# A two-layer diffusion step on one core: one weight chunk earlier in the stream, row loads on 4 partitions, a later bias table, four left-over products in one visit

## The chip, the cores and the metric

The kernel runs on one core of a Trainium2 chip. A core has four engines that compute: TensorE (PE in the rows; its weight loads are PEld), VectorE (DVE), ScalarE (ACT) and GpSimd (POOL). SyncE (SP) issues transfers. Each engine takes its instructions in order, and engines meet through semaphores. The metric is device microseconds of one execution: the median of three runs before the change is 1600.64 us (1600.35 to 1601.16).

## The reference

Two layers work on 384 tokens: 128 context tokens and 256 latent ones. A layer is a token mixer and a channel mixer, each between normalisations that a conditioning vector shifts, scales and gates. The channel mixer is a dense SwiGLU in layer 0 and a top-2-of-8 expert SwiGLU in layer 1.

```python
mod = silu(cvec) @ w_ada[l] + b_ada[l]        # six vectors of 1024: shift, scale, gate, twice
h = rms_norm(x, norm_g[l, 0]) * (1 + sc_m) + sh_m
q, k, v, u, vm, bg, cg, hx = split(h @ w_in[l])
bias = rpb[:, dr_i, dc_i]                     # neighbourhood attention: learned per head, by offset
s_loc = where(valid, q . kl * scale + bias, -1e30)
o = softmax([s_loc, q . k_ctx * scale]) . [vl, v_ctx]
y = concat(o, chunk_gating_mlp(u, vm), short_gated_conv(bg, cg, hx)) @ w_out[l]
x = x + gt_m * rms_norm(y, norm_g[l, 1])
h = rms_norm(x, norm_g[l, 2]) * (1 + sc_f) + sh_f
f = swiglu(h) if l == 0 else sum(gate_e * swiglu_e(h) for e in top 2 of 8)
x = x + gt_f * rms_norm(f, norm_g[l, 3])
```

## The kernel before

*The stream of weights.* All weights come as 375 chunks of 1 MB, 128 x 2048 in f32, in one fixed order (`stream()`, `PLACE` gives a chunk's number). SP loads them, each in two transfers of 512 KB (L541), into a ring of six slots, `raw`. Before it loads chunk n it waits on `s_pe` until TensorE has counted chunk n - 6 as done. Layer 0 begins with the eight modulation chunks ("ada") of the first four half vectors (`HEAD = 4`), then come the eleven projection chunks ("win") in the order `WIN_SEQ`, with a pair of modulation chunks behind each of the first six; the output projection, the dense layer and the eight experts of 33 chunks each follow. The activations `x` are loaded by SP after five chunks (`X_AFTER`).

*Three products for one.* Other than modulation, a chunk is split before use: ScalarE copies it rounded into one of three `whi` buffers (L747), VectorE writes the remainder `wlo` over the raw chunk (L1078), and TensorE makes three products of each 128 x 128 piece, hi*hi, lo*hi and hi*lo (L1584 to L1586). Activations are split the same way into `xhi` and `xlo` (L1154, L1156). Modulation chunks are used raw (L1626), in plain f32; a product in plain f32 stands as two records in the trace. The functions `upto(n)` on ScalarE and VectorE put the splits into the stream, in line with everything else that these engines do.

*The head.* TensorE makes a modulation pair; VectorE adds the bias row (`ada`, L1117; the row comes from GpSimd's `brow`, one DMA that repeats 512 numbers over 128 partitions); TensorE turns the row into columns (`ada_turn`, L1606), with filler products (`warm`, L1596) behind. It also transposes the normalised tokens (`turn_x`, L1649). ScalarE scales and shifts the transposed tiles (L781, L782), VectorE splits them, and the first projection chunk's products begin at L1584.

*The bias table.* VectorE repeats the 112 rows of `rpb` 64 times into `f`, GpSimd writes this 896 KB table to DRAM (`rpb_rows`), and once TensorE has counted the fourth projection chunk GpSimd reads it back in 16 skewed transfers (`bias_rows`, L624). VectorE adds the window mask (`masked_bias`, L1345) behind projection chunk number 6 of the sequence. Then the softmax units (`soft`, L1359 to L1369) run: units 0 to 3 attend to the context's own keys and need no bias, the units from 4 on (`N_OWN`) do, and each hands scaled scores on to ScalarE.

*The experts.* An expert has a shape that the routing decides at run time, and the kernel branches to one of four programs: one, two or three tiles of 128 tokens, or one tile and 32 left-over rows ("quarter"). In the quarter program the left-over rows are products of raw chunks in plain f32 (`rest`, L2087), placed in the main stream after every second chunk: chunks 0 and 1 through their split halves (`rest_split`), then two at a time. A `rest` reads a chunk from `raw` before VectorE writes its remainder over it, so VectorE's split of that chunk waits for it. `between` does the same among the down products, and `gathered` there fetches the next expert's rows in turned form.

Of the kernel before, what the change touches and what calls it, by code (L numbers as in the profile page):

```python
# [13 lines left out]
P = 128  # L14
NT = 3
# [31 lines left out]
X_AFTER = 5  # L47
# [22 lines left out]
def stream():  # L70

    out = [("ada", 0, j) for j in range(2 * HEAD)]
    for l in range(DEPTH):
        for p, w in enumerate(WIN_SEQ):
            out.append(("win", l, w))
            for i in ADA_AFTER[l].get(p, []):
                out += [("ada", l, 2 * i + h) for h in range(2)]
# [22 lines left out]
def after(n):  # L100

    return next((m for m in HALVED if m > n), HALVED[-1])

# [11 lines left out]
def build(nc, x_prompt, x_sample, cache_k, cache_v, c, c_ctx, w_ada, b_ada, norm_g, w_in, w_out, rpb,  # L115
          g_v, w_s, b_s, w_conv, w_ffn_gu, w_ffn_d, w_router, w_moe_gu, w_moe_d,
          y_prompt, y_sample, new_k, new_v, h_rows, y_rows, rpb_rows, gate_rows):
    with ExitStack() as ctx:
# [57 lines left out]
        pr = at("pr", 0, [P, NT, D_IN])  # L176
        qT = at("qT", 33792, [P, 4, NT * P])
# [219 lines left out]
        def turn_banks(s):  # L397

            if s == 0:
                return list(range(KT))  # L400
# [11 lines left out]
        def ada_bank(l, i):  # L412

            return 6 if (l, i) in ADA_IN_FFN else 5 + i % 2
# [120 lines left out]
        def _(sp):  # L535
            def load(n):
                if n >= RING:
                    sp.wait_ge(s_pe, n - RING + 1)
# [19 lines left out]
        def _(pool):  # L558
# [7 lines left out]
            def brow(l, i):  # L566
                if ADA_B * l + i >= 2:
                    pool.wait_ge(s_modr, ADA_B * l + i - 1)
                pool.dma_start(brow_of[:, i % 2, :],  # L569
                               bass.AP(b_ada.tensor, b_ada[l, 512 * i:512 * i + 512].offset, [[P, 4], [0, 32], [1, P]])  # L570
                               ).then_inc(s_brow[i % 2], 16)

            def norm_row(l, j):
# [3 lines left out]
                for h in range(2):  # L577
                    pool.dma_start(grow[:, h, :], bass.AP(norm_g.tensor, norm_g[l, j, 512 * h:512 * h + 512].offset,
                                                          [[P, 4], [0, 32], [1, P]])).then_inc(s_gb, 16)

            brow(0, 0)
# [22 lines left out]
            def shift_rows(l):  # L604
# [10 lines left out]
            pool.wait_ge(s_rep, 1)  # L615
            pool.dma_start(rpb_rows.rearrange("l r q j -> (l r) (q j)"),
                           f[0:7 * NH * DEPTH, 0:2, :].rearrange("p t n -> p (t n)")).then_inc(s_rows, 16)

# [10 lines left out]
            for l in range(DEPTH):  # L629
# [12 lines left out]
                else:  # L642
# [5 lines left out]
                    pool.wait_ge(s_tr, KT)  # L648
                pool.dma_start(gvb[:, :], bass.AP(g_v.tensor, g_v[l].offset, [[0, P], [1, D_CM]])
# [12 lines left out]
                if l == 0:  # L662
                    for i in range(6, MIXER):
                        brow(l, i)
                    pool.wait_ge(s_pe, PLACE["win", 0, WIN_SEQ[3]] + 1)
# [71 lines left out]
        def _(act):  # L737
# [3 lines left out]
            def split(n):  # L741
# [3 lines left out]
                if m >= SPL:  # L745
                    act.wait_ge(s_pe, HALVED[m - SPL] + 1)
# [15 lines left out]
            def norm(s, l, half, n_next):  # L762
# [5 lines left out]
                if s == 0:  # L768
                    act.wait_ge(s_x, 32)
                    act.wait_ge(s_const, N_CONST)  # L770
# [112 lines left out]
            def expert(T, quarter, e):  # L883
# [3 lines left out]
                def silu(b):  # L887
# [10 lines left out]
                    if quarter:  # L898
                        w = rest_width(b)
# [1361 lines left out]
```

## Time and profile before

| what | before |
|---|---|
| median of three runs | 1600.64 us |
| the profiled execution | 1607.02 us |
| its span, first to last instruction | 1605.2 us |
| TensorE busy | 1526.6 us, 95% |
| weight loads, VectorE, ScalarE, GpSimd busy | 77%, 63%, 54%, 11% |
| mean granted TensorE clock | 0.987 |
| chain that ended last, by engine | PE 88%, DVE 4%, DMA 3%, ACT 2% |
| bytes read and written in DRAM | 422.65 MB and 22.45 MB |

Times inside the trace count from the span's start. TensorE is busy for 95% of the span, and three lines, L1584 to L1586, hold 77% of it in the chain that ended last. The 5% where it is not busy stand in a few places: the slices at the start of the span, one slice at 120 us, the expert boundaries and the end.

### The profile page before, as it was taken

The numbers are of one execution on the slowest core, as the hardware profiler recorded it, in microseconds if no ns is written. First come the engines' busy times: TensorE is split into PE (matmuls) and PEld (weight loads), VectorE is DVE, ScalarE is ACT, GpSimd is POOL, SyncE is SP. The second block draws the span as 40 slices with busy tenths as digits, with TensorE's granted clock in tenths as the row PEclk, the third lists the DMA queues.
The fourth block names the chain that finished last, engine by engine and source line by source line (L and its number), as shares of the span: only waits on it lengthen the run. The fifth ranks groups of instructions, "written<-read, shape, count | busy, mean of one in ns | idle before, by whom it ended". The sixth has DMA issues, their size and how long they took to land.

```text
span 1605.2 us, 26359 instructions
## 1 busy us (share of the span) xinstructions
PE 1526.6 (95%) x11100; PEld 1240.8 (77%) x11100; DVE 1016.7 (63%) x935; ACT 865.0 (54%) x874; POOL 169.3 (11%) x175
## 2 busy tenths in 40 slices
PE   3989999999999999998999999999999989999993
PEld 3767777888888788787888888888888878777872
DVE  1425664333323554567988889888888966765665
ACT  1525543232222554546777777777777755554553
POOL 3120000000000310013002030300303010002001
PEclk8999999999999999999999999999999999999997
DMA  9994254777666573145999999999999988778882
GB/s 304 332 276 149 83 156 132 226 221 250 214 213 261 144 250 117 56 152 205 380 367 384 379 375 387 369 381 374 384 374 379 388 299 274 265 266 283 273 284 95
DMA packets 216658, 429.33 MB, mean 267 GB/s; under 512 B 23346, under 2 KB 64370, under 8 KB 215904
## 3 DMA queue, kind: packets, MB, share of 16 engines
q1 hardware_dynamic: 200448, 397.99, 71.1%
q0 software_dynamic: 14272, 22.66, 4.9%
q10 hardware_dynamic: 1808, 6.86, 1.1%
q8 instruction: 92, 1.51, 0.4%
q14 instruction: 38, 0.31, 0.1%
HBM read 422.65 MB, written 22.45 MB: 277 GB/s over the span
## 4 chain that ended last, share of the span: by engine, by line
PE 88%; DVE 4%; DMA 3%; ACT 2%; issue 1%; SPq 1%; ACTq 0%; POOL 0%; DVEq 0%; POOLq 0%
PE ps L1584 26%; PE ps L1586 25%; PE ps L1585 25%; PE ps L2087 3%; PE ps L1626 2%; DMA raw<-in_w_in_dram 2%; PE ps L2120 1%; PE ps L2054 1%; DMA raw<-in_w_ada_dram 1%; ACT whi L747 1%; DVE wlo L1078 1%; PE ps L1772 1%; DVE x L1176 1%; PE ps L1756 1%; PE ps L1741 1%
## 5 line engine op out<-in xcount | busy, mean ns | idle before, releaser
L1078 DVE TENSOR_TENSOR wlo<-raw,whi 128x2048 fp32r<-128x2048 f32 x327 | 745.8, 2290 | 343.0 <-ACT whi L747 249.7
L747 ACT ACTIVATE whi<-raw 128x2048 fp32r<-128x2048 f32 x327 | 626.4, 1918 | 470.1 <-PE ps L1586 233.0
L1584 PE MATMUL ps<-whi,xhi 128*128 128x512 f32 (+1 forms) x1352 | 536.6, 397 | 5.2 <-DVE xlo L1156 3.4
L1586 PE MATMUL ps<-whi,xlo 128*128 128x512 f32 (+1 forms) x1352 | 523.3, 387 | 0.0
L1585 PE MATMUL ps<-wlo,xhi 128*128 128x512 f32 (+1 forms) x1352 | 523.1, 387 | 0.0
L1584 PEld LDWEIGHTS ps<-whi,xhi 128*128 128x128 f32 x1352 | 255.0, 189 | 63.6 <-issue 9.7
L1586 PEld LDWEIGHTS ps<-whi,xlo 128*128 128x128 f32 x1352 | 254.8, 188 | 52.9
L1585 PEld LDWEIGHTS ps<-wlo,xhi 128*128 128x128 f32 x1352 | 255.2, 189 | 47.2
L1584 PE MATMUL ps<-whi,hhi 128*128 128x512 f32 x484 | 192.8, 398 | 0.0
L1586 PE MATMUL ps<-whi,hlo 128*128 128x512 f32 x484 | 188.9, 390 | 0.0
L1585 PE MATMUL ps<-wlo,hhi 128*128 128x512 f32 x484 | 188.6, 390 | 0.0
L1584 PEld LDWEIGHTS ps<-whi,hhi 128*128 128x128 f32 x484 | 90.9, 188 | 21.0 <-issue 3.3
L1586 PEld LDWEIGHTS ps<-whi,hlo 128*128 128x128 f32 x484 | 90.8, 188 | 19.6
L721 POOL DMA_INDIRECT y_rows<-f,lidx x24 | 35.7, 1489 | 655.1 <-ACT f L937 479.6
L1585 PEld LDWEIGHTS ps<-wlo,hhi 128*128 128x128 f32 x484 | 91.0, 188 | 17.7
L1626 PE MATMUL ps<-raw,cS 128*32 128x128 f32 x1536 | 51.4, 288 | 24.6 <-DMA raw<-in_w_ada_dram 24.6
L1626 PEld LDWEIGHTS ps<-raw,cS 128*32 128x32 f32 x1536 | 43.3, 115 | 33.9 <-issue 22.9
L1117 DVE TENSOR_TENSOR mrow<-ps,brow_of 128x128 f32<-128x128 f32 x16 | 4.7, 292 | 73.5 <-PE ps L1626 73.5
L569 POOL DMA_DIRECT2D brow_of<-in_b_ada_dram x24 | 16.8, 700 | 305.2 <-DVE mrow L1117 158.0
L696 POOL DMA_INDIRECT hx<-h_rows,lidx x21 | 44.3, 2110 | 9.3 <-issue 6.1
L996 ACT ACTIVATE pr<-ps 128x512 f32<-128x512 f32 (+1 forms) x36 | 19.9, 557 | 41.4 <-PE ps L1586 41.3
L907 ACT ACTIVATE hhi<-ps 128x512 fp32r<-128x512 f32 (+1 forms) x48 | 26.4, 550 | 27.2 <-PE ps L2054 13.6
(231 smaller groups left out, 1054.6 us busy)
## 6 DMA issues: line engine op xcount, KB each, us to landing
raw<-in_w_moe_gu_dram SPq DMA_DIRECT2D x352, 512.0 KB, 5.7
raw<-in_w_moe_d_dram SPq DMA_DIRECT2D x176, 512.0 KB, 5.1
raw<-in_w_ada_dram SPq DMA_DIRECT2D x96, 512.0 KB, 6.2
raw<-in_w_in_dram SPq DMA_DIRECT2D x44, 512.0 KB, 5.2
raw<-in_w_ffn_gu_dram SPq DMA_DIRECT2D x44, 512.0 KB, 7.2
raw<-in_w_ffn_d_dram SPq DMA_DIRECT2D x22, 512.0 KB, 6.3
raw<-in_w_out_dram SPq DMA_DIRECT2D x16, 512.0 KB, 4.2
bias<-rpb_rows POOLq DMA_DIRECT2D x32, 96.0 KB, 6.4
```

The lines of the kernel that those rows point to most:

```text
L569: pool.dma_start(brow_of[:, i % 2, :], bass.AP(b_ada.tensor, b_ada[l, 512 * i:512 * i + 512].offset, [[P, 4], [0, 32], [1, P]])).then_inc( ...
L696: pool.indirect_dma_start(out=hx[:, i, :], out_offset=None, in_=h_rows[:, :], in_offset=bass.IndirectOffsetOnAxis(ap=lidx[:, e, i:i + 1], ...
L721: pool.indirect_dma_start(out=y_rows[:, :], out_offset=bass.IndirectOffsetOnAxis(ap=lidx[:, e, i:i + 1], axis=0), in_=f[:, i, :], in_offse ...
L747: act.activation(whi[m % SPL][:, :], raw[n % RING][:, :], ACT.Copy).then_inc(s_hi, 1)
L907: act.activation(hhi[:, kts.start:kts.stop, 0:P * T], ps[:, bank, 0:P * T * len(kts)].rearrange("p (k n) -> p k n", k=len(kts)), ACT.Copy) ...
L996: act.activation(pr[:, t, 512 * b:512 * b + width], ps[:, t, 0:width], ACT.Copy).then_inc(s_pr, 1)
L1078: dve.tensor_tensor(wlo[n % RING][:, :], raw[n % RING][:, :], whi[NTH[n] % SPL][:, :].bitcast(F32), ALU.subtract).then_inc(s_lo, 1)
L1584: pe.matmul(out, a_hi, w_hi, start=start, stop=False)
L1585: pe.matmul(out, a_hi, w_lo, start=False, stop=False)
L1586: return pe.matmul(out, a_lo, w_hi, start=False, stop=stop)
L1626: ins = pe.matmul(ps[32 * j:32 * j + 32, bank, 0:P], cS[:, 4 * h + k, :], w[:, k, P * j:P * j + P], start=(h == 0 and k == 0), stop=(h == ...
L2087: ins = pe.matmul(o, xsum[:, kt, P:P + QUARTER], m, start=(kt == 0 and i == 0), stop=(kt == KT - 1 and i == len(weights) - 1))
```

## The change

Seven edits go together.

1. **Stream.** The first projection chunk moves ahead of the last two modulation chunks, and `x` is loaded after four chunks instead of five. TensorE still uses that chunk after the pair, so `s_pe` counts in another order than the stream's; `done(n)` translates.
2. **Head on TensorE, VectorE and ScalarE.** The first seven transposes go ahead of the last modulation pair, the last pair's outputs use other columns of their bank, fillers stand on both sides of the last column product, VectorE splits the first projection chunk before the last row add, and ScalarE fetches the square-root table earlier.
3. **Row loads.** `brow` and `grow` are loaded on partitions 0, 32, 64, 96 and on 1, 33, 65, 97, by two DMAs; the rest of the tiles is set to zero at the start.
4. **The repeated bias table** has a tile of its own, and its write to DRAM moves from the head to behind the last transpose of the head, in front of the layer's other small loads on GpSimd. ScalarE waits for that write at the second projection chunk, before it fills the space again.
5. **Bias reads** wait for the sixth projection chunk instead of the fourth.
6. **Mask** of layer 0: from behind projection chunk number 6 to in front of softmax unit 4.
7. **Quarter experts.** `visit` makes four left-over chunks in a row, after every fourth chunk; the left-over rows' own preparation (`more`) and the split halves come after the first and the second chunk; ScalarE's first silu of left-over rows waits for `s_rest`.

The core of the diff, edits 1 to 3:

```diff
-X_AFTER = 5
+X_AFTER = 4
...
     out = [("ada", 0, j) for j in range(2 * HEAD)]
+    out.insert(2 * HEAD - 2, ("win", 0, WIN_SEQ[0]))
     for l in range(DEPTH):
         for p, w in enumerate(WIN_SEQ):
-            out.append(("win", l, w))
+            if l or p:
+                out.append(("win", l, w))
...
+def done(n):
+
+    first = PLACE["win", 0, WIN_SEQ[0]]
+    return first + 3 if n == first else n if first < n <= first + 2 else n + 1
...
             def load(n):
                 if n >= RING:
-                    sp.wait_ge(s_pe, n - RING + 1)
+                    sp.wait_ge(s_pe, done(n - RING))
...
-                pool.dma_start(brow_of[:, i % 2, :],
-                               bass.AP(b_ada.tensor, b_ada[l, 512 * i:512 * i + 512].offset, [[P, 4], [0, 32], [1, P]])
-                               ).then_inc(s_brow[i % 2], 16)
+                for g in range(2):
+                    pool.dma_start(brow_of[g:P:32, i % 2, :],
+                                   b_ada[l, 512 * i:512 * i + 512].rearrange("(j n) -> j n", j=4)
+                                   ).then_inc(s_brow[i % 2], 16)
...
             for i in range(HEAD):
                 ada(0, i)
-                if i == 2:
+                if i == HEAD - 3:
                     scaled(0, 0, 0)
+                if i == HEAD - 2:
+                    upto(PLACE["win", 0, WIN_SEQ[0]])
             mod_columns(0, 0)
-            upto(PLACE["win", 0, WIN_SEQ[0]])
```

Edits 4 to 6:

```diff
-            pool.wait_ge(s_rep, 1)
-            pool.dma_start(rpb_rows.rearrange("l r q j -> (l r) (q j)"),
-                           f[0:7 * NH * DEPTH, 0:2, :].rearrange("p t n -> p (t n)")).then_inc(s_rows, 16)
...
                     pool.wait_ge(s_tr, KT)
+                    pool.wait_ge(s_rep, 1)
+                    pool.dma_start(rpb_rows.rearrange("l r q j -> (l r) (q j)"),
+                                   repeated[0:7 * NH * DEPTH, :]).then_inc(s_rows, 16)
...
-                    pool.wait_ge(s_pe, PLACE["win", 0, WIN_SEQ[3]] + 1)
+                    pool.wait_ge(s_pe, PLACE["win", 0, WIN_SEQ[5]] + 1)
                     bias_rows(l)
...
                         for u in units_at(j, 0):
+                            if u == N_OWN and l == 0:
+                                masked_bias(l)
                             if u == N_OWN:
                                 dve.wait_ge(s_bias, l + 1)
...
-                    if p == (3 if l else 6):
+                    if p == 3 and l:
                         masked_bias(l)
```

Edit 7:

```diff
+                def visit(c):
+                    for i in range(4):
+                        rest(c + i)
...
-                    if quarter and q % 2 == 0:
-                        rest(N_GU + q + 2)
-                        rest(N_GU + q + 3)
+                    if quarter and (N_GU + q) % 4 == 0:
+                        visit(N_GU + q + 2)
...
-                more(T, quarter, e)
+                if not quarter:
+                    more(T, quarter, e)
                 for c in range(N_GU):
                     ins = gate_up_chunk(c)
                     if quarter and c == 0:
-                        rest_split(0)
+                        more(T, quarter, e)
+                        continue
+                    if quarter and c == 1:
+                        pe_done(rest_split(0))
                         ins = rest_split(1)
                     pe_done(ins)
-                    if quarter and c % 2 == 0:
-                        rest(c + 2)
-                        rest(c + 3)
+                    if quarter and c == 1:
+                        visit(2)
+                    if quarter and c and c % 4 == 0:
+                        visit(c + 2)
```

TensorE's order at the end of the head, before: `raw0` and `raw1` are the slots of the last modulation pair, `sel,mrow` the column product, `ident,f` the transposes, `whi0,xhi` the first projection product.

```order
L1626 MATMUL ps<-raw0,cS_68 32x128 x16
L1626 MATMUL ps<-raw1,cS_68 32x128 x16
L1606 MATMUL ps<-sel,mrow 128x8
L1649 MATMUL ps<-ident,f 128x128 x15
L1606 MATMUL ps<-sel,mrow 128x8
L1649 MATMUL ps<-ident,f 128x128 x9
L1584 MATMUL ps<-whi0,xhi 128x512
```

After, the transposes of the first seven tiles and the column product of the third row stand ahead of the pair (now in slots 1 and 2), and fillers, `ident` alone, stand around the last column product:

```order
L1665 MATMUL ps<-ident,f 128x128 x12
L1623 MATMUL ps<-sel,mrow 128x8
L1665 MATMUL ps<-ident,f 128x128 x9
L1613 MATMUL ps<-ident 128x128 x6
L1642 MATMUL ps<-raw1,cS_69 32x128 x16
L1642 MATMUL ps<-raw2,cS_69 32x128 x16
L1613 MATMUL ps<-ident 128x128 x3
L1623 MATMUL ps<-sel,mrow 128x8
L1613 MATMUL ps<-ident 128x128 x8
L1665 MATMUL ps<-ident,f 128x128 x3
L1601 MATMUL ps<-whi0,xhi 128x512
```

What moved: 21 of the 24 transposes are now ahead of the last modulation pair, and between the pair and the first projection product stand one column product, eleven fillers and three transposes.

VectorE's order around the mask of layer 0, before: L1345 adds `win_mask`, and L1359 to L1369 are the first softmax unit, three rows:

```order
L1078 TENSOR_TENSOR wlo_53<-raw,whi 128x2048 [waits s_hi]
L1339 COPY kc<-ps 128x384 [waits s_qk]
L1345 TENSOR_TENSOR bias<-bias,win_mask 128x3072 [waits s_const,s_ld0_0]
L1359 TENSOR_SCALAR f<-ps 128x2x128 [waits s_sc]
L1368 TENSOR_REDUCE nm<-f 128x2 [waits s_dv]
L1369 TENSOR_SCALAR nm<-nm 128x2 [waits s_dv]
```

After, the place in front of unit 4, whose first two rows are L1379 and L1382; L1374 to L1384 are unit 3, and `wlo_54` is the split of a chunk:

```order
L1374 TENSOR_SCALAR f<-ps 128x2x128 [waits s_sc]
L1383 TENSOR_REDUCE nm<-f 128x2 [waits s_dv]
L1384 TENSOR_SCALAR nm<-nm 128x2 [waits s_dv]
L1096 TENSOR_TENSOR wlo_54<-raw,whi 128x2048 [waits s_hi]
L1360 TENSOR_TENSOR bias<-bias,win_mask 128x3072 [waits s_const,s_ld0_0]
L1379 SCALAR_TENSOR_TENSOR f<-ps,bias 128x2x256 [waits s_pt,s_sc,s_bias]
L1382 TENSOR_SCALAR f<-ps 128x2x128
```

What moved: the mask has left its place in front of unit 0 and stands between the split of a chunk and the first row of unit 4, which waits for it through `s_bias`.

TensorE's order at a visit in the gate and up chunks of a quarter expert, before (`raw,xsum` are the left-over products, the others the main ones):

```order
L1584 MATMUL ps<-whi,xhi 128x512
L1585 MATMUL ps<-wlo_54,xhi 128x512
L1586 MATMUL ps<-whi,xlo 128x512
L2087 MATMUL ps<-raw,xsum 32x128 x32
L1584 MATMUL ps<-whi,xhi 128x512
L1585 MATMUL ps<-wlo_49,xhi 128x512
```

and after:

```order
L1601 MATMUL ps<-whi,xhi 128x512
L1602 MATMUL ps<-wlo_50,xhi 128x512
L1603 MATMUL ps<-whi,xlo 128x512
L2105 MATMUL ps<-raw,xsum 32x128 x64
L1601 MATMUL ps<-whi,xhi 128x512
L1602 MATMUL ps<-wlo_51,xhi 128x512
```

What moved: a visit is 64 products of four chunks where it was 32 of two, and it comes after every fourth chunk's main products.

## Rows read from the trace of the kernel before

**Rows 1.** The DMA row of the slices, page part 2: tenths of busy time in 40 slices.
```profile
DMA  9994254777666573145999999999999988778882
```

**Rows 2.** Timeline of the head: start us, us, engine, line, operation, count, [idle before <-releaser].
```profile
39.96 1.95 PE L1626 MATMUL ps<-raw,cS 128*32 128x128 f32 x64
...
41.98 0.29 DVE L1117 TENSOR_TENSOR mrow<-ps,brow_of 128x128 f32<-128x128 f32 x1 [2.31 <-PE ps L1626]
...
43.28 1.91 ACT L747 ACTIVATE whi<-raw 128x2048 fp32r<-128x2048 f32 x1 [6.65 <-DMA raw<-in_w_in_dram]
...
43.76 0.29 PE L1606 MATMUL ps<-sel,mrow 128*128 128x8 f32 x2
...
45.23 2.29 DVE L1078 TENSOR_TENSOR wlo<-raw,whi 128x2048 fp32r<-128x2048 f32 x1 [0.82 <-ACT whi L747]
...
45.44 0.56 ACT L782 ACTIVATE hf<-ps,modc 128x256 f32<-128x256 f32 x1
...
47.44 0.35 DVE L1154 CAST xhi<-hf 128x384 fp32r<-128x384 f32 x1
...
48.53 0.47 PE L1584 MATMUL ps<-whi,xhi 128*128 128x512 f32 x1 [3.45 <-DVE xlo L1156]
```

**Rows 3.** Windows: stretch, length, each engine's busy us, granted clock, DMA share, GB/s.
```profile
10.80:43.30 32.50, 18.70 (x297) 15.70 (x298) 3.64 (x10) 5.41 (x11) 4.80 (x7) 0.84 1.05 363
...
121.60:125.30 3.70, 3.70 (x11) 2.93 (x10) 0.77 (x2) 0.24 (x1) 0.00 (x0) 0.50 0.03 10
```

**Rows 4.** DMA issues, 0 to 140 us: operation, count, KB each, us from issue to landing.
```profile
rpb_rows<-f POOLq DMA_DIRECT2D x1, 896.0 KB, 7.5
brow_of<-in_b_ada_dram POOLq DMA_DIRECT2D x10, 64.0 KB, 6.6
```

**Rows 5.** Timeline of the second and third w_in chunk.
```profile
54.78 1.92 ACT L747 ACTIVATE whi<-raw 128x2048 fp32r<-128x2048 f32 x1 [3.15 <-DMA raw<-in_w_in_dram]
...
59.02 0.99 SPq L541 DMA_DIRECT2D raw<-in_w_in_dram  x2
...
60.80 0.50 PE L1584 MATMUL ps<-whi,xhi 128*128 128x512 f32 x1
```

**Rows 6.** Timeline 96 to 121 us: the bias reads, and what waits behind them.
```profile
96.07 10.32 POOL L624 DMA_DIRECT2D bias<-rpb_rows  x16
...
104.71 23.57 SPq L541 DMA_DIRECT2D raw<-in_w_in_dram  x10
...
117.58 1.91 ACT L747 ACTIVATE whi<-raw 128x2048 fp32r<-128x2048 f32 x1 [16.15 <-DMA raw<-in_w_in_dram]
...
120.41 0.90 PE L1722 MATMUL ps<-ident,pr 128*128 128x128 f32 x3 [7.26 <-ACT qT L950]
```

**Rows 7.** Timeline of VectorE 140 to 152 us: the mask and the fifth softmax unit.
```profile
140.74 3.35 DVE L1345 TENSOR_TENSOR bias<-bias,win_mask 128x3072 f32<-128x3072 f32 x1
...
150.92 0.69 DVE L1364 SCALAR_TENSOR_TENSOR f<-ps,bias 128x512 f32<-128x512 f32 x1 [0.69 <-PE ps L1753]
```

**Rows 8.** Timeline of the seventh expert's start: ScalarE's cadence, split and left-over products, two visits.
```profile
1303.04 1.92 ACT L747 ACTIVATE whi<-raw 128x2048 fp32r<-128x2048 f32 x1 [0.80 <-PE ps L1586]
...
1305.76 1.92 ACT L747 ACTIVATE whi<-raw 128x2048 fp32r<-128x2048 f32 x1 [0.80 <-PE ps L1586]
...
1314.03 0.42 PE L2087 MATMUL ps<-whi,xsum 128*32 128x128 f32 x8
...
1320.86 2.00 PE L2087 MATMUL ps<-raw,xsum 128*32 128x128 f32 x62
...
1328.45 1.95 PE L2087 MATMUL ps<-raw,xsum 128*32 128x128 f32 x64
...
1330.34 0.50 PE L1584 MATMUL ps<-whi,xhi 128*128 128x512 f32 x1
...
1336.00 1.96 PE L2087 MATMUL ps<-raw,xsum 128*32 128x128 f32 x64
```

**Rows 9.** DMA issues, 1320 to 1400 us.
```profile
raw<-in_w_moe_gu_dram SPq DMA_DIRECT2D x32, 512.0 KB, 4.4
```

## What was predicted before the changed kernel ran

> **What bounds the kernel now.** I read the row of slices first: the DMA digits stand at 9 over the first three slices, fall to 2 to 7 for most of the first half, and are 9 again from slice 20 to 33 [rows 1]. So the kernel starts bound by transfers, runs its middle on TensorE, and has both busy in the experts. A gain therefore counts only where TensorE itself stands still, and there are three such places in the reach of this change. The timeline of the head shows the first: TensorE finishes the last modulation pair at 41.9, but its first projection product starts at 48.53, since the first w_in chunk lands last, at 43.28, and ScalarE (1.91) and VectorE (2.29) split it before VectorE touches the activations [rows 2]. The second is a wait of 7.26 us at 120.41 on a ScalarE copy. ScalarE sits in order behind a w_in chunk that it had waited 16.15 us for; just before, GpSimd had issued the bias reads, 10.32 us from 96.07 [rows 6]. The third is in the last two experts, the only ones with left-over rows: each visit to the left-over products interrupts the main stream [rows 8].
>
> **The change part by part.** Durations are of the profiled execution: span 1605.2, own time 1607.02, which is 6.4 above the median 1600.64; the sum is taken off both alike.
>
> *Head.* The two last modulation chunks now land after the w_in chunk, so its split is done early. The table write (896 KB) leaves the head, and seven row loads of 64 KB shrink to a few KB [rows 4]: 1.38 MB, at 363 GB/s of the stretch [rows 3] 3.8 us. The last of the same chunks so lands near 43.28 - 3.8 = 39.5. From there: half of the 1.95 us of modulation products, 0.98; the row add, 0.29; from the column product to the end of the first normalised tile on ScalarE, 43.76 to 46.00, 2.24; its split to the first product, 47.44 to 48.53, 1.09: 4.6 [rows 2]. First product at 44.1, 4.4 earlier. The eight warm products laid before the last transpose are covered by this chain; if TensorE still ran at 1.2 GHz they would take some 4 us and cost 2. What is late next is the second w_in chunk: ready at 54.78, used at 60.80 [rows 5]. The table write still precedes it, so it gains only 1 to 3 us, and after 4.2 of splitting (1.92 and 2.29) it serves at 55.3 to 58; TensorE would come to it at 55 to 56.5. I take 56.6: **-4.2** (ends -2 and -6). SP's following loads now wait for the end of the first projection chunk: its three loads go out together near 54, where before the second of them went out at 59.02 [rows 5]. That lands the third at the time it did, covered by 8 us of products.
>
> *Row loads on 4 partitions, memsets.* Two DMAs per row instead of one, and two memsets on GpSimd. A row is asked for a pair ahead, so nothing waits: 0 (ends -0.5 and +1).
>
> *Bias table.* The 16 reads now wait for the sixth projection chunk instead of the fourth, and the chunk that ScalarE waited for loads undisturbed. Asked for at 104.7 and landing at 117.58, it took 12.9; a load's half lands 4.4 after its issue where traffic is lighter [rows 9], a whole one some 5.5 after. Then ScalarE copies at 112.9 in these times, and TensorE arrives at 113.2: the 7.26 fall to 0.3, -7.0. TensorE's clock stood at half, 1.2 GHz, for 121.6 to 125.3, following that idle stretch [rows 3]; without it half of 3.7 is not lost, and the six transposes ahead of it gain 0.4: -2.2. Together **-9.2** (ends -5, if half the wait stays, and -9.7).
>
> *Mask on the bias.* Its 3.35 us on VectorE moves from in front of unit 0 to in front of unit 4 of the softmax. The idle 0.69 before unit 4 covers a part, so 2.66 at most is new [rows 7]. Units 0 to 3 start earlier by the freed time only as far as their scores are there; I take 0.7 of it, and unit 4 starts 2.0 later. Behind it stand the other bias units, and TensorE has the products of another chunk for perhaps 0.4 of that: **+1.6** (ends 0 and +3).
>
> *Left-overs, per expert.* From visit to visit, 7.55 us; TensorE does 24 main products in 5.66 of that, where ScalarE's cadence in an expert without left-overs is 2.72 a chunk, 5.44 for two [rows 8]. So a visit costs 0.22 outside itself, and with the start and end of its own run I take 0.37 (ends 0.22 and 0.5). Two chunks a visit make 16 visits, four make 8: 8 x 0.37 x 2 experts = -5.9. Against it: a chunk is loaded into its slot when the chunk six before is done. The fourth of a visit is so asked for one chunk (2.72) and three left-overs (2.8, from 1.89 for two) before it is read, 5.5, less the tail of a product, 5.2. A load takes 0.5 until its second issue [rows 5] and 4.4 [rows 9], 4.9, and more in a row of four: I take 0.4 per visit, six visits, two experts, +4.4 (ends 0 and +18). In the first of the two the gathering of the last expert's rows crosses such visits; I price that as three left-overs more, +2.6. The third piece: the 128 records of split products at an expert's start took 6.83 us, 1314.03 to 1320.86, where 64 later ones take 1.89 [rows 8]: 3 us were issue gaps behind the branch into the expert. A chunk of 2.72 now runs ahead of them and hides 2.2 of it, twice: -4.4 (ends 0 and -5.4). Sum **-3.3** (ends -9 and +15).
>
> The Trainium skill (Runtime: NRT & Kernel Launch, "Instruction fetch mechanics") says that a taken branch outside the fetched window stalls until its page is fetched. By that the gap belongs to the branch and work laid between covers it, -4.4; if instead any long run of cheap products outran the fetch, the term would be 0. The visits of the trace show no gap, so the first is taken.
>
> Sum: -4.2 - 9.2 + 1.6 - 3.3 = -15.1. 1607.0 - 15.1 = 1591.9 under the profiler, 1585.5 as a median.
>
> **The rivals.**
> *The bias reads only move their harm.* They now start with the ninth, tenth and following weight loads, and ScalarE waits in order for the ninth chunk at the start of the eighth. For it: their issues alone ran from 96.07 to 106.4, and the load beside them took 12.9 [rows 6]. Against: that chunk has about 12 us from its issue to that place, and TensorE has three chunk slices before it needs ScalarE. It would give back 7.3 and part of the clock, 8 us: 1593.5.
> The Trainium skill (DMA: Bandwidth & Descriptors, "Queues, rings and completion order") has each DMA engine take turns, packet by packet, between the queues that have work. By this rule the reads take the same share from whatever loads run beside them, and the wait would go over to the ninth chunk, 1593.5; what the trace shows of the sixth chunk agrees with the share, and only the longer lead speaks against the price.
>
> *The head gains nothing lasting.* Transfers bind until the third w_in chunk, and its place in the stream is the same. For it: DMA at 9 to slice 3. Against: 1.4 MB leave the way or come later than the last modulation chunk. The -4.2 fall away: 1589.7.
>
> *The visits starve: slower.* In the last two experts the fourth left-over of each visit waits for its load. The price is (load time - 5.2) for 12 visits; at 6.6 it is 17 against the 10.3 that the visits and the gaps save, and the total is -15.1 + 10: 1595.5. From 7.1 on it eats everything that the head and the bias give, 22 in all, and at 8.0 it costs 34 and the kernel stands near 1612. For it: transfers run at 9 there. Against: a load's half takes 4.4 in this stretch, and the queue empties between bursts.
>
> *The reorder changes no critical step* (the copy at 120.41 waits for something else): only the experts' -3.3 and part of the head remain, 1595.
>
> **Chances.** Forecast 0.58; bias reads move their harm 0.13; head lost 0.14; visits starve to 1595 or so 0.07, to slower 0.04; no critical step 0.04. The forecast's own range is 1580 to 1591. The range of 8 in 10 reaches to the bias and head cases and, below, to visits that never wait: 1577 to 1595. The median of this kernel spreads by about 0.05%, and 0.2%, 3.2 us, is about what can be told from no change: faster 0.93, same 0.03, slower 0.04.
>
> **What would show it.** The first projection product near 44 and the second chunk's near 56.6 with the clock at full; the wait at the copy under 1 us, near 110 in the new times, and no half clock there; a wait of 1 to 2 us on VectorE before the score product of unit 5; visits of some 3.7 us every 15, with waits on raw of some tenths before their fourth quarter; the issue gaps at the start of the last two experts down to under 1 us. It would be wrong if a ScalarE wait for w_in of over 10 us stands before the ninth chunk, or if TensorE waits over 1 us for raw at most visits.

## The result, and the profile after

The changed kernel takes 1596.41 us in the median of eight runs (1592.98 to 1598.47), the kernel before 1600.88 on the same chip. The ratio is 0.9971, 95% interval 0.9960 to 0.9981: 4.6 us faster (3.0 to 6.4), where 15.1 were forecast, and above the range's upper end of 1595.

The page of after: TensorE's busy tenths, the DMA tenths, and the chain by engine.

```profile
PE   5999999999999999999999999999999999999993
DMA  9885325667665572246999999999999987788772
...
PE 85%; DMA 6%; DVE 5%; ACT 2%; SPq 1%; issue 1%; ACTq 0%; POOL 0%; DVEq 0%; POOLq 0%
```

The middle is fuller than it was: no slice of TensorE after the first stands below 9 until the last. But the chain holds 6% of DMA where it had 3%: waits for transfers have come in somewhere.

The head of after (start, us, engine, line; L1601 answers to L1584, L1642 to L1626, L760 to L747):

```profile
31.65 1.91 ACT L760 ACTIVATE whi<-raw 128x2048 fp32r<-128x2048 f32 x1 [4.08 <-DMA raw<-in_w_in_dram]
...
38.58 1.95 PE L1642 MATMUL ps<-raw,cS 128*32 128x128 f32 x64
...
40.60 0.29 DVE L1133 TENSOR_TENSOR mrow<-ps,brow_of 128x128 f32<-128x128 f32 x1 [4.71 <-PE ps L1642]
...
42.86 0.36 DVE L1168 CAST xhi<-hf 128x384 fp32r<-128x384 f32 x1 [0.98 <-ACT hf L796]
...
43.96 0.47 PE L1601 MATMUL ps<-whi,xhi 128*128 128x512 f32 x1 [0.23 <-DVE xlo L1170]
...
48.27 2.01 ACT L760 ACTIVATE whi<-raw 128x2048 fp32r<-128x2048 f32 x1
...
50.31 2.29 DVE L1096 TENSOR_TENSOR wlo<-raw,whi 128x2048 fp32r<-128x2048 f32 x1
...
55.01 0.50 PE L1601 MATMUL ps<-whi,xhi 128*128 128x512 f32 x1
...
69.57 0.50 PE L1601 MATMUL ps<-whi,xhi 128*128 128x512 f32 x1 [1.35 <-DVE wlo L1096]
```

The first w_in chunk is split from 31.65, before TensorE makes the last modulation pair at 38.58; in [rows 2] it came at 43.28, after it. The first product starts at 43.96 instead of 48.53, the second chunk's at 55.01 instead of 60.80 [rows 5]. The third chunk's products wait 1.35 for their split. The second chunk itself is no longer late: ScalarE copies it at 48.27 without a wait and VectorE has split it by 52.60, 2.4 before TensorE comes to it.

The sixth chunk and the mask in after; then the stretch of the sixth chunk by windows (length, busy of each engine, granted clock):

```profile
106.22 1.92 ACT L760 ACTIVATE whi<-raw 128x2048 fp32r<-128x2048 f32 x1 [10.36 <-DMA raw<-in_w_in_dram]
...
109.06 0.88 PE L1740 MATMUL ps<-ident,pr 128*128 128x128 f32 x6
...
136.22 3.35 DVE L1360 TENSOR_TENSOR bias<-bias,win_mask 128x3072 f32<-128x3072 f32 x1
...
141.87 0.92 PE L1759 MATMUL ps<-kc,qT 64*128 64x384 f32 x4 [2.40 <-DVE nm L1384]
```

```profile
108.00:112.00 4.00, 3.91 (x21) 3.02 (x20) 2.76 (x2) 2.10 (x5) 0.00 (x0) 1.00 0.72 232
```

TensorE no longer waits at the place where [rows 6] have 7.26 (here 109.06), and the clock stays at 2.4 GHz (1.00). In their place stands a wait of 2.40 for softmax unit 4, which VectorE starts only when the mask is done; at the mask's old place this wait was 0.5.

The waits of TensorE on raw chunks in the last two experts of after (total, times, longest), and then the two places in the eighth expert where most of it stands:

```profile
PE ps L2105 <- DMA raw<-in_w_moe_gu_dram: 4.7, 7, 1.6
...
PE ps L2138 <- DMA raw<-in_w_moe_d_dram: 3.7, 3, 2.4
```

```profile
1440.35 1.03 POOL L723 DMA_INDIRECT hx<-y_rows,near  x1 [3.18 <-issue]
...
1453.92 1.08 PE L2105 MATMUL ps<-raw,xsum 128*32 128x128 f32 x32 [0.66 <-DMA raw<-in_w_moe_gu_dram]
...
1456.59 1.08 PE L2105 MATMUL ps<-raw,xsum 128*32 128x128 f32 x32 [1.59 <-DMA raw<-in_w_moe_gu_dram]
...
1524.97 0.99 POOL L723 DMA_INDIRECT xlo<-y_rows,near  x1 [79.10 <-PE ps L1603]
...
1536.39 1.07 PE L2138 MATMUL ps<-raw,hsum 128*32 128x256 f32 x16 [0.85 <-DMA raw<-in_w_moe_d_dram]
1539.88 1.22 PE L2138 MATMUL ps<-raw,hsum 128*32 128x256 f32 x16 [2.43 <-DMA raw<-in_w_moe_d_dram]
```

8.4 us in all. 5.53 of them stand in the two visits that start some 5 us after the last of three gatherings of earlier experts' rows by GpSimd (L723; the first of each three is shown).

### The profile page after: what moved, and what is told of

It reads as the page before. It is cut to its first block, busy times and chain, and to the rows that moved or that the text cites. A ratio compares the mean times of both kernels' runs of the same rounds, so it can differ in the third digit from the quotient of the medians.

```text
span 1594.2 us, 26456 instructions
## 1 busy us (share of the span) xinstructions
PE 1526.3 (96%) x11134; PEld 1245.8 (78%) x11134; DVE 1017.8 (64%) x935; ACT 865.9 (54%) x875; POOL 176.6 (11%) x201
## 4 chain that ended last, share of the span: by engine, by line
PE 85%; DMA 6%; DVE 5%; ACT 2%; SPq 1%; issue 1%; ACTq 0%; POOL 0%; DVEq 0%; POOLq 0%
PE ps L1601 25%; PE ps L1603 24%; PE ps L1602 24%; DMA raw<-in_w_moe_gu_dram 3%; PE ps L1642 2%; PE ps L2105 2%; DMA raw<-in_w_moe_d_dram 1%; PE ps L2072 1%; DMA raw<-in_w_ada_dram 1%; SPq L552 1%; DMA raw<-in_w_in_dram 1%; DVE wlo L1096 1%; ACT whi L760 1%; PE ps L1790 1%; DVE x L1190 1%; PE ps L2138 1%
## 5 line engine op out<-in xcount | busy, mean ns | idle before, releaser
L760 ACT ACTIVATE whi<-raw 128x2048 fp32r<-128x2048 f32 x327 | 626.6, 1919 | 463.4 <-PE ps L1603 244.5
L1601 PE MATMUL ps<-whi,xhi 128*128 128x512 f32 (+1 forms) x1352 | 534.3, 395 | 4.9 <-DVE wlo L1096 1.6
L1601 PEld LDWEIGHTS ps<-whi,xhi 128*128 128x128 f32 x1352 | 254.0, 188 | 62.5 <-issue 8.1
L1601 PE MATMUL ps<-whi,hhi 128*128 128x512 f32 x484 | 192.9, 399 | 0.0
L1601 PEld LDWEIGHTS ps<-whi,hhi 128*128 128x128 f32 x484 | 91.3, 189 | 19.3 <-issue 1.0
L1642 PE MATMUL ps<-raw,cS 128*32 128x128 f32 x1536 | 52.6, 292 | 16.7 <-DMA raw<-in_w_ada_dram 16.7
L1642 PEld LDWEIGHTS ps<-raw,cS 128*32 128x32 f32 x1536 | 44.0, 117 | 26.1 <-issue 12.1
L581 POOL DMA_DIRECT2D brow_of<-in_b_ada_dram x48 | 27.4, 576 | 293.2 <-DVE mrow L1133 149.7
L2105 PE MATMUL ps<-raw,xsum 128*32 128x128 f32 x1280 | 39.0, 274 | 4.8 <-DMA raw<-in_w_moe_gu_dram 4.7
L2105 PEld LDWEIGHTS ps<-raw,xsum 128*32 128x32 f32 x1280 | 34.1, 110 | 10.1 <-DMA raw<-in_w_moe_gu_dram 7.2
```

What stands on the lines that cost most here:

```text
L581: pool.dma_start(brow_of[g:P:32, i % 2, :], b_ada[l, 512 * i:512 * i + 512].rearrange("(j n) -> j n", j=4)).then_inc(s_brow[i % 2], 16)
L760: act.activation(whi[m % SPL][:, :], raw[n % RING][:, :], ACT.Copy).then_inc(s_hi, 1)
L1601: pe.matmul(out, a_hi, w_hi, start=start, stop=False)
L1642: ins = pe.matmul(ada_out(l, i)[32 * j:32 * j + 32, :], cS[:, 4 * h + k, :], w[:, k, P * j:P * j + P], start=(h == 0 and k == 0), stop=(h ...
L2105: ins = pe.matmul(o, xsum[:, kt, P:P + QUARTER], m, start=(kt == 0 and i == 0), stop=(kt == KT - 1 and i == len(weights) - 1))
```

## The experiments

Each was timed against the kernel before on the same chip; differences in us are the ratio times 1600.

**The kernel before, again.** No edit.

> The kernel before, profiled a second time. The first profiled execution took 1607.02 us against a median of 1600.88, and from the two traces the change takes 11.0 us off the span, but only 4.5 off the median. Theory 1: the 7.26 us wait of TensorE behind the bias reads, and the half clock after it, were longer in that one execution than they usually are; the second profile then has an own time near 1601 and this wait at 1 to 3 us, with the rest of the trace alike within 1 us. Theory 2 (rival): the wait is there in every execution, 7 us again, and the 6 us of surplus stand elsewhere in the first trace, in the head or in the experts, or are spread over it.

Ratio 1.0000 (0.9991 to 1.0008), profiled own time 1601.68. The wait at the sixth chunk is there again, so theory 1 fell:

```profile
120.51 1.54 PE L1722 MATMUL ps<-ident,pr 128*128 128x128 f32 x6 [7.17 <-ACT qT L950]
```

Until the seventh expert the two traces lie within about 2 us of each other (0.6 at the end of that stretch). The surplus of the first profile is at the start of the last two experts. The first split product and the first raw visit behind the split ones, second profile:

```profile
1314.58 0.43 PE L2087 MATMUL ps<-whi,xsum 128*32 128x128 f32 x8
...
1318.10 1.93 PE L2087 MATMUL ps<-raw,xsum 128*32 128x128 f32 x64
...
1446.15 0.43 PE L2087 MATMUL ps<-whi,xsum 128*32 128x128 f32 x8 [0.16 <-DVE xsum L1218]
...
1449.67 1.93 PE L2087 MATMUL ps<-raw,xsum 128*32 128x128 f32 x64
```

The eighth expert in the first profile, which the prediction did not show:

```profile
1448.99 0.43 PE L2087 MATMUL ps<-whi,xsum 128*32 128x128 f32 x8 [0.16 <-DVE xsum L1218]
...
1455.00 1.99 PE L2087 MATMUL ps<-raw,xsum 128*32 128x128 f32 x64
```

The split products take 3.52 in both experts here, against 6.83 [rows 8] and 6.01 in the first profile: 5.8 us that this execution does not have, near the 5.3 by which it is ahead at the end. "Issue gaps" of that size stand in no other trace of these runs. Smaller ones do: 0.41 and 1.14 at the start of the seventh expert with edit 7 undone, 1.14 there with edits 1 to 4 alone (both below).

**Edit 7 undone.**

```diff
...
-                    if quarter and (N_GU + q) % 4 == 0:
-                        visit(N_GU + q + 2)
+                    if quarter and q % 2 == 0:
+                        rest(N_GU + q + 2)
+                        rest(N_GU + q + 3)
...
-                if not quarter:
-                    more(T, quarter, e)
+                more(T, quarter, e)
...
```

> The changed kernel with edit 7 undone (left-overs in pairs, preparation and split halves as before). The trace of after shows about 3 us gained in the seventh expert and 6 lost in the eighth, where TensorE waits for the chunks of a visit that are loaded beside gathered rows. Theory 1 (the visits lose in sum): 1593.5, 3 faster than the changed kernel. Theory 2 (the loss in the eighth expert is of that execution alone, the visits gain 3 to 6 as predicted): 1599.5 to 1602.

1590.21 (1589.59 to 1590.97), ratio 0.9938 (0.9926 to 0.9951): 9.9 faster than before, where the changed kernel gains 4.6. Edit 7 costs some 5 to 6 us. In its trace TensorE waits for no raw chunk in the eighth expert, although GpSimd gathers the same rows there. What a visit saves can be read from ScalarE's splits at the same phase, four chunks apart, first in this kernel and then in the changed one:

```profile
1350.22 1.92 ACT L760 ACTIVATE whi<-raw 128x2048 fp32r<-128x2048 f32 x1 [2.92 <-PE ps L1601]
...
1365.90 1.92 ACT L760 ACTIVATE whi<-raw 128x2048 fp32r<-128x2048 f32 x1 [2.92 <-PE ps L1601]
```

```profile
1349.51 1.92 ACT L760 ACTIVATE whi<-raw 128x2048 fp32r<-128x2048 f32 x1 [0.80 <-PE ps L1603]
...
1365.10 1.92 ACT L760 ACTIVATE whi<-raw 128x2048 fp32r<-128x2048 f32 x1 [0.80 <-PE ps L1603]
```

15.68 with two visits, 15.59 with one: 0.09 for a visit that is left out.

**Bias reads at the fourth chunk again**, in the changed kernel.

```diff
-                    pool.wait_ge(s_pe, PLACE["win", 0, WIN_SEQ[5]] + 1)
+                    pool.wait_ge(s_pe, PLACE["win", 0, WIN_SEQ[3]] + 1)
```

> The changed kernel with the bias reads waiting for the fourth projection chunk again. Theory 1 (the later reads save the wait that the first trace of before shows): 9 us slower than the changed kernel, 1605, with a wait of TensorE of some 7 us on a ScalarE copy behind the sixth chunk. Theory 2 (in usual executions the reads hold up that chunk by little): 1597 to 1599, with a wait of 1 to 3 us.

1605.01, ratio 1.0033 (1.0023 to 1.0044), slower than the changed kernel by 8.6 (medians) to 9.9 (ratios): theory 1. Its runs spread from 1600.5 to 1607.1; the profiled one, the lowest, shows a wait of 5.5 at that place.

**Visits of four in the seventh expert only.**

```diff
-                    if quarter and (N_GU + q) % 4 == 0:
+                    if quarter and e == NE - 1 and q % 2 == 0:
+                        rest(N_GU + q + 2)
+                        rest(N_GU + q + 3)
+                    if quarter and e < NE - 1 and (N_GU + q) % 4 == 0:
                         visit(N_GU + q + 2)
...
-                    if quarter and c == 1:
+                    if quarter and e == NE - 1 and c:
+                        if c == 1:
+                            rest(2)
+                            rest(3)
+                        elif c % 2 == 0:
+                            rest(c + 2)
+                            rest(c + 3)
+                    elif quarter and c == 1:
                         visit(2)
-                    if quarter and c and c % 4 == 0:
+                    elif quarter and c and c % 4 == 0:
                         visit(c + 2)
```

> The changed kernel with visits of four in the seventh expert only; in the eighth two left-over chunks at a time, the split halves after its second chunk as changed. Theory 1 (the visits of four lose some 6 us in the eighth expert): 1590.5 to 1592. Theory 2 (the time is lost there in any case, to loads beside the gathered rows): 1595 to 1597, with the waits on raw now in front of the pairs or in front of ScalarE.

1590.89, ratio 0.9944 (0.9929 to 0.9959): theory 1. The loss is in the eighth expert. In the seventh no gain of the visits is seen, since the kernel without any is at 1590.21; but this run keeps edit 7's start of the experts, which costs pairs 1.70 in the eighth (below), so a gain of that size could hide in it.

**Edit 5 alone**, in the kernel before.

```diff
-                    pool.wait_ge(s_pe, PLACE["win", 0, WIN_SEQ[3]] + 1)
+                    pool.wait_ge(s_pe, PLACE["win", 0, WIN_SEQ[5]] + 1)
```

> The kernel before with edit 5 alone: the bias reads wait for the sixth projection chunk instead of the fourth. Theory 1 (the reads hold up the sixth chunk in every execution; the second profile of before shows the wait again): 7 to 9 us faster than before, 1591 to 1593, with TensorE's wait on ScalarE's copy under 1 us and the clock full after it; up to 2 less if the mask then waits for the reads. Theory 2 (the 8.6 us that the early reads cost in the changed kernel come from what else was changed around them, the table written later above all): under 3 us faster, 1597 or more.

1600.77, ratio 1.0007 (0.9998 to 1.0016): nothing. Theory 1 fell; theory 2 has the number, but not the cause that it puts first, since the table is written at its old place here. The trace gains the wait and gives it back (waits in brackets; the last line is a window, its clock the number behind the engines):

```profile
108.78 1.92 ACT L747 ACTIVATE whi<-raw 128x2048 fp32r<-128x2048 f32 x1 [8.37 <-DMA raw<-in_w_in_dram]
...
138.29 3.36 DVE L1345 TENSOR_TENSOR bias<-bias,win_mask 128x3072 f32<-128x3072 f32 x1 [8.08 <-DMA bias<-rpb_rows]
...
142.69 0.80 PE L1739 MATMUL ps<-kc,qT 64*128 64x128 f32 x4 [8.09 <-DVE nm L1369]
```

```profile
140.00:150.00 10.00, 7.12 (x30) 5.00 (x31) 7.59 (x15) 4.55 (x19) 0.00 (x0) 0.65 0.04 9
```

The sixth chunk is split at 108.78 instead of 117.58 [rows 6], but at its old place the mask waits 8.08 for the late reads, softmax units 0 to 3 behind it wait although they need no bias, and TensorE stands for 8.09; the clock falls there too.

**Edits 5 and 6**, in the kernel before.

```diff
-                    pool.wait_ge(s_pe, PLACE["win", 0, WIN_SEQ[3]] + 1)
+                    pool.wait_ge(s_pe, PLACE["win", 0, WIN_SEQ[5]] + 1)
...
                         for u in units_at(j, 0):
+                            if u == N_OWN and l == 0:
+                                masked_bias(l)
...
-                    if p == (3 if l else 6):
+                    if p == 3 and l:
                         masked_bias(l)
```

> The kernel before with edits 5 and 6 together: later bias reads, and the mask in front of softmax unit 4. Alone, edit 5 gained 10.9 us up to the seventh projection chunk and gave 9.6 back at the mask, which waited for the reads. Theory 1 (the two edits need each other): 8 to 9 us faster than before, 1591, what the first wait costs less some 2 for the mask. Theory 2 (the later reads hold up whatever comes, the output projection's loads next): 0 to 4 faster, 1596 or more.

1593.80, ratio 0.9962 (0.9949 to 0.9976): 6.1 faster (3.8 to 8.2), of theory 1's kind and less than it says. The trace shows the 2.4 behind the mask:

```profile
145.94 1.65 PE L1743 MATMUL ps<-kc,qT 64*128 64x384 f32 x4 [2.40 <-DVE nm L1369]
```

In this execution TensorE ran at half clock behind that wait (0.50 from 145.90 to 148.90), in the changed kernel it did not (1.00 from 141 to 145). The eleven products behind it took about 1.4 us longer for that, which is part of what theory 1 has too much. So the mask's move is not only a price: it is what lets the later reads pay.

**Edits 1 to 4 alone**: edit 7 undone as above, and 5 and 6 as well.

```diff
-                    pool.wait_ge(s_pe, PLACE["win", 0, WIN_SEQ[5]] + 1)
+                    pool.wait_ge(s_pe, PLACE["win", 0, WIN_SEQ[3]] + 1)
...
-                            if u == N_OWN and l == 0:
-                                masked_bias(l)
...
-                    if p == 3 and l:
+                    if p == (3 if l else 6):
                         masked_bias(l)
```

> The changed kernel with edits 5, 6 and 7 undone: what is left are the stream, the head's order, the row loads and the table's place. Theory 1 (the 5.8 us that TensorE is ahead at the second projection chunk stay): 1594 to 1595. Theory 2 (the bias reads at their old place, with the table written later, give part of it back by a longer wait at the sixth chunk): 1596.5 to 1599, with more than 9 us between TensorE's end and ScalarE's copy there.

1595.82, ratio 0.9977 (0.9968 to 0.9986): 3.7 faster (2.2 to 5.1), between the two theories. The wait at the sixth chunk is 6.84, not over 9. With the 6.1 of edits 5 and 6 it makes 9.8, the 9.9 of all six: the two parts add up. Which of edits 1, 2 and 4 gives what was not taken apart; edit 3 is, below.

**The second gathering later**, in the changed kernel.

```diff
-                        pool.wait_ge(s_pe, PLACE["exp", NE - 1, N_GU - 1] + 1)
+                        pool.wait_ge(s_pe, PLACE["exp", NE - 1, N_GU + 4] + 1)
```

> The changed kernel with the second round of gathered rows in the eighth expert waiting for the fifth down chunk instead of the last gate and up chunk. Theory 1 (these gathers beside the loads of a visit cost the 5 us at chunks 26 to 29 of that expert): 4 to 5 us faster than the changed kernel, 1591.5 to 1592.5, and the waits of TensorE on raw there under 0.5 us. Theory 2 (they slow whatever visit comes next, or the end of the expert then waits for the rows): within 1.5 of the changed kernel, 1595 to 1598.

1592.73 (1587.45 to 1595.95), ratio 0.9956 (0.9942 to 0.9970): 2.4 faster than the changed kernel by the ratios, 3.7 by the medians. In the trace the second place is gone and the first stays, TensorE's waits in the eighth expert being

```profile
PE ps L2105 <- DMA raw<-in_w_moe_gu_dram: 4.0, 4, 2.9
```

and no line for L2138. The 512 KB loads issued from 1524 to 1532 us take 3.9 us in the median to land, where they took 6.9 in the changed kernel beside the gathering. The mechanism is theory 1's, its gain somewhat smaller; the runs spread over 8.5 us and the two intervals overlap, so the size is not sharp. The first place was not moved in any run; that it has the same cause is argued from its position, and from the 7.5 us that loads issued from 1440 to 1447 take there.

Together with the run without edit 7: pairs beside the same gatherings leave no wait, and a visit of four without the gathering leaves none. At this place it took both.

**Pairs, with the new start of the expert.**

```diff
-                    if quarter and (N_GU + q) % 4 == 0:
-                        visit(N_GU + q + 2)
+                    if quarter and q % 2 == 0:
+                        rest(N_GU + q + 2)
+                        rest(N_GU + q + 3)
...
                     if quarter and c == 1:
-                        visit(2)
-                    if quarter and c and c % 4 == 0:
-                        visit(c + 2)
+                        rest(2)
+                        rest(3)
+                    if quarter and c and c % 2 == 0:
+                        rest(c + 2)
+                        rest(c + 3)
```

> The changed kernel with left-overs in pairs in both experts, but their preparation and split halves still behind the first and second chunk. Theory 1 (the issue gaps at the start of these experts, 3 us each, stood only in the first profiled execution of before, so there is nothing to hide): 1589 to 1591.5, as with edit 7 undone, 1590.2. Theory 2 (the gaps are there often and the chunk ahead hides them): 1585 to 1587.5.

1592.73 (1591.21 to 1596.16), ratio 0.9967 (0.9954 to 0.9979): not faster than with all of edit 7 undone but slower, by 2.5 (medians) to 4.6 (ratios). Theory 2 fell, and the order costs something that theory 1 did not say. Behind the split halves the next chunk's products wait, in both experts:

```profile
1310.91 0.47 PE L1601 MATMUL ps<-whi,xhi 128*128 128x512 f32 x1 [1.70 <-DVE wlo L1096]
```

Two of 1.70 are 3.4. ScalarE's buffers are held until the split halves are done: its next copies start at 1305.85, after an idle 3.14 that ended with left-over products. So the next split is late. A visit of four hides it (the changed kernel has no such wait), a pair does not.

**The mask in four pieces**, edit 7 undone.

```diff
-                dve.tensor_tensor(bias[:, :, :].rearrange("p h (m k) -> p (h m) k", k=GW),
...
+                for h in ([at] if at is not None else range(0, NH, 2)):
+                    dve.tensor_tensor(bias[:, h:h + 2, :].rearrange("p h (m k) -> p (h m) k", k=GW),
...
-                            if u == N_OWN and l == 0:
-                                masked_bias(l)
...
+                            if u >= N_OWN and l == 0:
+                                if UNITS[u][1] not in [h for _, h in UNITS[N_OWN:u]]:
+                                    masked_bias(l, UNITS[u][1])
...
```

> Edit 7 undone, and the mask of layer 0 in four pieces of 128x768, each in front of the first softmax unit that reads it, instead of 3.35 us in front of unit 4. Theory 1 (TensorE waits 2.4 us for that unit in the trace of this kernel, and VectorE idles before the later ones): 2 us faster than with edit 7 undone, 1588. Theory 2 (the time is taken by the pieces later, or TensorE's wait there is covered): 1589.5 to 1591.

1587.40 (1586.36 to 1589.75), ratio 0.9927 (0.9914 to 0.9939): theory 1, and by its median the fastest version, 11.7 faster than before and some 7 to 9 faster than the changed kernel. The first piece:

```profile
134.90 0.95 DVE L1359 TENSOR_TENSOR bias<-bias,win_mask 128x768 f32<-128x768 f32 x1
```

It takes 0.95 where the whole took 3.35, and TensorE's wait of 2.4 behind it is gone.

**Edit 3 undone as well**, in that version.

```diff
-                for g in range(2):
-                    pool.dma_start(brow_of[g:P:32, i % 2, :],
-                                   b_ada[l, 512 * i:512 * i + 512].rearrange("(j n) -> j n", j=4)
...
+                pool.dma_start(brow_of[:, i % 2, :],
+                               bass.AP(b_ada.tensor, b_ada[l, 512 * i:512 * i + 512].offset, [[P, 4], [0, 32], [1, P]])
...
```

> The kernel with edit 7 undone and the mask in four pieces, with edit 3 undone as well: bias and gain rows again repeated over 128 partitions by the transfer, no zeroing of the tiles. Theory 1 (nothing waits for these rows): 1587 to 1588.5, as with edit 3. Theory 2 (the seven row loads of 64 KB hold up the chunks of the head, some 1.2 us at the rate of that stretch, or an add of VectorE waits for a row): 1588.6 to 1590.

1591.63 (1589.34 to 1591.79), ratio 0.9943 (0.9930 to 0.9957): 2.6 (ratios) to 4.2 (medians) slower. Theory 2 in kind, at two to three times its size. One modulation wait and the first split, with the rows repeated and then on 4 partitions:

```profile
29.95 1.93 PE L1640 MATMUL ps<-raw,cS 128*32 128x128 f32 x32 [7.21 <-DMA raw<-in_w_ada_dram]
...
35.14 1.91 ACT L757 ACTIVATE whi<-raw 128x2048 fp32r<-128x2048 f32 x1 [5.77 <-DMA raw<-in_w_in_dram]
```

```profile
26.04 1.94 PE L1643 MATMUL ps<-raw,cS 128*32 128x128 f32 x32 [3.06 <-DMA raw<-in_w_ada_dram]
...
31.42 1.91 ACT L760 ACTIVATE whi<-raw 128x2048 fp32r<-128x2048 f32 x1 [4.01 <-DMA raw<-in_w_in_dram]
```

The first chunk is there 3.72 earlier without the repeated rows; in the other traces with rows on 4 partitions it is split between 31.27 and 31.65. From 26 to 28 us the DMA engines are busy throughout in both, but move 260 GB/s with the repeated rows and 376 without. So theory 1's "nothing waits for these rows" misses that the weight chunks wait beside them.

## Why the prediction was wrong

The sum was -11.8 for the head, the bias and the mask, and -3.3 for the experts. The first part measured -9.9, the second about +5.3.

*Head.* The first product was forecast at 44.1 and seen at 43.96, and -4.2 stand against -3.7 measured alone. Three steps missed. The second chunk was to be split at 55.3 to 58 and to hold TensorE until 56.6; it was split by 52.60 and held nothing, and 55.01 is when TensorE came to it, as the 55 to 56.5 given for that say. The third chunk was said to be covered, and waits 1.35. And row loads were booked with 1.3 us of transfer (448 KB of the 1.38 MB) and nothing else; repeated rows cost 2.6 to 4.2, which would be most of the head.

*Bias.* The wait went from 7.26 to nothing and the clock stayed at 2.4 GHz, as forecast. The rival in which the reads take the time from a later chunk did not come about: TensorE waits for no w_in chunk behind them. With the mask, -7.6 forecast, -6.1 measured.

*Mask.* Priced at +1.6, it shows as a wait of 2.4 where 0.5 stood. The price was near, the meaning was missed: without it the reads at the sixth chunk gain nothing, since the mask in front of unit 0 takes up the wait. I asked what the mask's new place costs, not what its old place would have cost once the reads were late.

*Experts.* The step that failed: 8.6 of the 10.5 us between forecast and result. Its three terms:
- Visits, -5.9 at 0.37 each. They save 0.09 each, 1.4 for 16. The 0.22 of [rows 8] compared a visit's period with the cadence of another expert, and 0.15 was put on top without a row.
- Loads, +4.4 and +2.6 (0.4 for twelve visits is 4.8, not the 4.4 that the sum has). The trace of after has 8.4. The size was near, the place wrong: 5.53 stand in the two visits behind gathered rows, where the prediction had 4.4 spread over twelve visits and 2.6 at a gather of the seventh expert.
- Issue gaps, -4.4. The step that turned the sign of the term. It read 3 us a time from one execution, and a second one has none of them. The profiled execution's surplus over the median, 6.4, was written down and taken off both kernels alike, though it stood in part just there. The Trainium skill (Runtime: NRT & Kernel Launch, "Instruction fetch mechanics") puts such stalls to a taken branch; the traces agree in so far as a pause of varying length stands at the entry of the seventh expert (2.05 us in the first profile, 1.56 in the second). They do not at the eighth, where TensorE has no such pause in either, and work laid behind the branch does not gain a fixed amount. What set the longer gaps in the first execution stays open.

The sum of the seen terms, -1.4 and +8.4, is 7.0, somewhat more than the 5.3 to 6.2 measured; at the start of the seventh expert the kernel with edit 7 undone has gaps of 1.6 in its own trace, which may be the rest.

*Chances.* The rival that came true in kind was "the visits starve", 1595.5, and it had 0.07. Its condition, loads of over 5.2 us, was met where other traffic was (6.9 in the median beside the second gathering). That its 1595.5 lies near 1596.41 is luck all the same: it sets 17 us of waits in twelve visits against 10.3 saved, and the runs show 8.4 and 1.4.

## What to carry to other kernels

Before a gap is priced, ask whether it is in every execution: where a profiled execution stands above the median, a second profile says which of its waits are ordinary. When a transfer is made later, look for what stands in line at its consumer, and move the consumer in the same step. Work in larger lots saved little here on an engine that is busy (0.09 us a visit), and it shortens the time that each load has; it failed first where a second stream of transfers ran beside it.

## What the runs showed of the hardware

Row loads of 64 KB, repeated over 128 partitions, delayed the first w_in chunk by 3.72 us; six of them were issued before it landed, and by their bytes they would take 1.1 at the 363 GB/s of [rows 3]. The Trainium skill (DMA: Bandwidth & Descriptors, "Why small descriptors are slow (HBM only)") has each piece of a transfer carry a fixed overhead; that the engines are busy and move less, 260 GB/s against 376, agrees in kind with it, but no run here shows how much of the 3.72 is such an overhead. Gathered rows in the eighth expert, three issues of 1 to 2 us each, left TensorE in waits for loads that ended 8 to 11 us after the last of them, where the left-overs came four at a time.
